# Cross-attention keys and values of two sequences projected in one pass, the second pair kept in DRAM

## The edit

`memory_kv` is called once, in segment 0, for both sequences. Four memory tiles are normed into the 512 columns of `hAC[:, HC]`; the norms of the second sequence's tiles are started there too. Each key block is one group of matmuls of 512 columns instead of 256, evicted in two halves, and there are 8 value tiles instead of 4; every one passes a slot of weight (1, 1). The second sequence's results go into `big`, unused until segment 1, from there to DRAM (`kvkeep`, 1 MB), and are loaded over `kxT` and `vx` in segment 4, after the last cross-attention of the first sequence. The call in segment 4 and its norms are gone. The diff:

```diff
@@ -324,23 +324,22 @@
             return Filler(iter(()), 0, iter(()), 0, totals.get(i))
         return Filler(attention(i), 8 * (4 * (i % NG) + 4) + 2, linear(i, norms), 2 + 4 * (9 if norms else 7), totals.get(i))
 
-    def memory_kv(s, slot, between):
+    def memory_kv(slot, between):
+
         hn = P.n_of("norm2")
         for c in range(4):
             w = P.slab("w_xkv", c * 512)
-            if c < 2:
-                for cb in range(4):
-                    n = P.n_of("kx")
-                    P.add("kx", bank=P.pool(), w=w, s=s, c=c * 4 + cb, xn=hn)
-                    P.release(P.jobs[-1].b, ("kx.act" if cb % 2 == 0 else "kx.dve", n // 2 + 1))
-                    slot(0.5, 0.5)
-                    between(c * 4 + cb)
-            else:
-                for mt in range(2):
-                    n = P.n_of("vx")
-                    P.add("vx", bank=P.pool(), w=w, s=s, t=mt, c=c - 2)
-                    P.release(P.jobs[-1].b, ("vx.act" if mt % 2 == 0 else "vx.dve", n // 2 + 1))
-                    slot(1, 1)
+            for cb in range(4):
+                if c < 2:
+                    P.add("kx", bank=P.pool(), frees=("kx.act",) if cb % 2 == 0 else ("kx.dve",), w=w, c=c * 4 + cb, xn=hn)
+                    n, kind = P.n_of("kx"), "kx"
+                else:
+                    P.add("vx", bank=P.pool(), w=w, t=cb, c=c - 2)
+                    n, kind = P.n_of("vx"), "vx"
+                P.release(P.jobs[-1].b, (kind + (".act" if cb % 2 == 0 else ".dve"), (n + 1) // 2))
+                slot(1, 1)
+                between(c * 4 + cb)
+        P.add("kvsave")
 
     def cross(ci, slot, late):
 
@@ -462,12 +461,16 @@
                 pass
             waits = [3]
         else:
-            for mt in range(2):
-                norm2(3, HC, mt)
+            norm2(3, HC, 0)
+            norm1("mem", 1, 0, 0)
+            norm2(3, HC, 1)
+            norm1("mem", 1, 0, 1)
+            waits = [None, 2, None, 3]
 
         def between():
-            if waits:
-                norm2(1, HC, waits.pop(0))
+            t = waits.pop(0) if waits else None
+            if t is not None:
+                norm2(1 if ci >= 0 else 3, HC, t)
 
         if i < ngrp:
             project_rest(i, between, (lambda: f.slot(1, 0)) if ci < 0 else (lambda: f.slot(0.5, 0)))
@@ -476,33 +479,24 @@
                 P.add("xpre", t=t, at=P.x_last)
         if ci < 0:
             def next_norm(k):
-                if k % 2 == 1:
+                if k % 2 == 1 and k < 8:
                     norm2(0, HA, k // 2)
-                else:
+                elif k < 8:
                     norm1("x", 0, 1, k // 2)
 
-            memory_kv(0, f.slot, next_norm)
+            memory_kv(f.slot, next_norm)
             f.end_attention()
             continue
         cross(ci, f.slot, bool(waits))
+        if i == NG:
+            P.add("kvload", s=1)
         f.settle()
         ws = (P.slab("w_xo", 0), P.slab("w_xo", 512))
         for t in residual("xo", ws, ci, 2):
             f.slot(2 if t < 2 else 0, 0)
-        kv = i < ngrp and i % NG == 0
         for q in range(4):
-            if kv and q == 3:
-                f.settle()
-                for mt in range(2):
-                    norm1("mem", i // NG, 0, mt)
-                up(ci, q, lambda wa, wl: f.slot(wa, 0))
-                for mt in range(2):
-                    norm2(3, HC, mt)
-            else:
-                up(ci, q, f.slot)
+            up(ci, q, f.slot)
             down(ci, q, f.slot)
-        if kv:
-            memory_kv(i // NG, lambda wa, wl: f.slot(wa, 0), nothing)
         P.totals[i] = f.end()
         if i == ngrp - 1:
             P.add("xpre", t=3)
@@ -535,6 +529,7 @@
     gfin_d = dt("gfin", [128, D])
     out_d = dt("out", [nseq, T, D], kind="ExternalOutput")
     wcopy_d = dt("wcopy", [len(P.known), 128, 8, 512], BF16, kind="Internal")
+    kv_d = dt("kvkeep", [128, 8, 512], BF16, kind="Internal")
     dram_w = {"w_in": w_in_d, "w_out": w_out_d, "w_xq": w_xq_d, "w_xkv": w_xkv_d, "w_xo": w_xo_d, "w_up": w_up_d}
 
     def slab_view(name, c0):
@@ -557,7 +552,7 @@
                 "const.dve t5c.dve start.dve xn.dve norm2.dve qp.dve kp.dve ks.dve gp.dve vg.dve gm.dve top.dve "
                 "gate.dve t5.dve ho.dve gq.dve gc.dve gr.dve gn.dve ge.dve gf.dve kx.dve vx.dve op.dve xv.dve xo.dve up.dve "
                 "dn.dve fin.dve "
-                "cst blk aug wgl mask t5in gfin xt w0 w1 w2 k0 k1 k2 out0 out1 out2 out3 x1_0 x1_1 x1_2 x1_3").split():
+                "cst blk aug wgl mask t5in gfin kvs kvl xt w0 w1 w2 k0 k1 k2 out0 out1 out2 out3 x1_0 x1_1 x1_2 x1_3").split():
             S[name] = st.enter_context(nc.semaphore(name.replace(".", "_")))
 
         cst = sb("cst", [128, 448], F32)
@@ -619,6 +614,9 @@
         gstat = sb("gstat", [128, 2, 12], F32)
         kxT = sb("kxT", [128, 8, MEM], BF16)
         vx = sb("vx", [128, 2, D], BF16)
+        big2 = big[:, :, :].rearrange("p a b -> p (a b)")
+        kxT_2 = big2[:, 0:2048].rearrange("p (a b) -> p a b", b=MEM)
+        vx_2 = big2[:, 2048:4096].rearrange("p (a b) -> p a b", b=D)
         qxT = sb("qxT", [128, 2, G], BF16)
         PTx = sb("PTx", [128, 2, G], BF16)
         rtmp = sb("rtmp", [128, 2, G], BF16)
@@ -746,7 +744,7 @@
                     if j.c == 0:
                         e.wait_ge(S["norm2.dve"], j.xn)
                     for k in range(8):
-                        i = e.matmul(bank[:, 0:256], wk[:, k, (j.c % 4) * 128:(j.c % 4 + 1) * 128], hAC[:, HC, k, 0:256],
+                        i = e.matmul(bank[:, :], wk[:, k, (j.c % 4) * 128:(j.c % 4 + 1) * 128], hAC[:, HC, k, :],
                                      start=k == 0, stop=k == 7)
                     i.then_inc(S["kx.pe"], 1)
                 elif j.kind == "vx":
@@ -774,9 +772,11 @@
                         i.then_inc(S["xq.pe"], 1)
                 elif j.kind == "xs":
                     e.wait_ge(S["xq.act"], 2 * (j.n // 2 + 1))
-                    if j.h == 0 and j.g == 0:
-                        e.wait_ge(S["kx.act"], 4 * (j.s + 1))
-                        e.wait_ge(S["kx.dve"], 4 * (j.s + 1))
+                    if j.h == 0 and gi == 0:
+                        e.wait_ge(S["kx.act"], 4)
+                        e.wait_ge(S["kx.dve"], 4)
+                    if j.h == 0 and gi == NG:
+                        e.wait_ge(S["kvl"], 32)
                     for c2 in range(2):
                         i = e.matmul(bank[:, :], kxT[:, 2 * j.h + c2, j.c * 128:(j.c + 1) * 128], qxT[:, c2, :],
                                      start=c2 == 0, stop=c2 == 1)
@@ -787,9 +787,9 @@
                         i = e.matmul(bank[:, :], ones_b[:], PTx[:, mt, :], start=mt == 0, stop=mt == 1)
                     i.then_inc(S["xl.pe"], 1)
                 elif j.kind == "xv":
-                    if j.h == 0 and j.g == 0:
-                        e.wait_ge(S["vx.act"], 2 * (j.s + 1))
-                        e.wait_ge(S["vx.dve"], 2 * (j.s + 1))
+                    if j.h == 0 and gi == 0:
+                        e.wait_ge(S["vx.act"], 4)
+                        e.wait_ge(S["vx.dve"], 4)
                     c0 = (2 * j.h + j.c) * 128
                     for mt in range(2):
                         i = e.matmul(bank[:, :], vx[:, mt, c0:c0 + 128], PTx[:, mt, :], start=mt == 0, stop=mt == 1)
@@ -916,10 +916,11 @@
                     e.copy(S_b[:, :, :], S_f[:, :, :]).then_inc(S["gs.act"], 1)
                 elif j.kind == "kx" and j.n % 2 == 0:
                     e.wait_ge(S["kx.pe"], j.n + 1)
-                    e.copy(kxT[:, j.c, :], bank[:, 0:256]).then_inc(S["kx.act"], 1)
-                elif j.kind == "vx" and j.t == 0:
+                    e.copy(kxT[:, j.c, :], bank[:, 0:256])
+                    e.copy(kxT_2[:, j.c, :], bank[:, 256:512]).then_inc(S["kx.act"], 1)
+                elif j.kind == "vx" and j.t % 2 == 0:
                     e.wait_ge(S["vx.pe"], j.n + 1)
-                    e.copy(vx[:, j.t, j.c * 512:(j.c + 1) * 512], bank[:, :]).then_inc(S["vx.act"], 1)
+                    e.copy((vx, vx_2)[j.t // 2][:, 0, j.c * 512:(j.c + 1) * 512], bank[:, :]).then_inc(S["vx.act"], 1)
                 elif j.kind == "xq":
                     e.wait_ge(S["xq.pe"], j.n + 1)
                     e.activation(qxT[:, j.c, :], bank[:, :], AF.Copy, scale=1.0 / 16).then_inc(S["xq.act"], 1)
@@ -1085,10 +1086,11 @@
                                            ALU.mult).then_inc(S["gf.dve"], 1)
                 elif j.kind == "kx" and j.n % 2:
                     e.wait_ge(S["kx.pe"], j.n + 1)
-                    e.tensor_copy(kxT[:, j.c, :], bank[:, 0:256]).then_inc(S["kx.dve"], 1)
-                elif j.kind == "vx" and j.t == 1:
+                    e.tensor_copy(kxT[:, j.c, :], bank[:, 0:256])
+                    e.tensor_copy(kxT_2[:, j.c, :], bank[:, 256:512]).then_inc(S["kx.dve"], 1)
+                elif j.kind == "vx" and j.t % 2:
                     e.wait_ge(S["vx.pe"], j.n + 1)
```

(15 more changed lines are left out.)

## The program it belongs to

```python
D_MODEL, BATCH, SEQ, MEM_LEN, X_HEADS = 1024, 16, 2048, 256, 4   # D_FF = 4096

    for l in range(DEPTH):                       # DEPTH = 1
        h = rms_norm(x, norm_mix[l])
        proj = h @ w_in[l]                       # queries, keys, values of both head groups, gates
        ...
        x = x + jnp.concatenate([o_a, o_g], axis=-1) @ w_out[l]   # o_a: block-sparse attention, o_g: gated linear attention
        h = rms_norm(x, norm_xattn[l])
        m = rms_norm(mem, norm_mem[l])
        qx = (h @ w_xq[l]).reshape(B, T, X_HEADS, X_HEAD_DIM)
        kx, vx = jnp.split(m @ w_xkv[l], 2, axis=-1)              # what the change is about
        kx = kx.reshape(B, M, X_HEADS, X_HEAD_DIM)
        vx = vx.reshape(B, M, X_HEADS, X_HEAD_DIM)
        s = jnp.einsum('bthd,bmhd->bhtm', qx, kx).astype(jnp.float32) * (X_HEAD_DIM ** -0.5)
        p = jax.nn.softmax(s, axis=-1).astype(vx.dtype)
        ox = jnp.einsum('bhtm,bmhd->bthd', p, vx).reshape(B, T, D_MODEL)
        x = x + ox @ w_xo[l]
        h = rms_norm(x, norm_mlp[l])
        x = x + jnp.square(jax.nn.relu(h @ w_up[l])) @ w_down[l]
    return rms_norm(x, norm_final)
```

## Baseline

| | |
|---|---|
| median of 3 runs | 2350.03 us (2336.81 to 2351.99) |
| profiled execution | 2352.93 us, span 2351.4 us of the slowest core |
| spans of the 8 cores | 2329.7 to 2351.4 us |
| TensorE busy (PE) | 2108.4 us, 90% |
| VectorE busy (DVE) | 1079.0 us, 46% |
| ScalarE busy (ACT) | 1049.6 us, 45% |
| chain that ended last | PE 67%, DMA 11%, ACT 8%, DVE 7%, issue 6% |

### One profiled run, no edit

The page is one execution under the profiler, slowest core; times in us unless marked ns, Lnnn a source line. Parts: engine busy times, 40 slices in busy tenths (PEclk is TensorE's granted clock), DMA queues, the critical chain, the costliest instruction groups (busy, mean ns, idle before and its releaser), DMA issues.

```text
span 2351.4 us, 36435 instructions; the slowest of 8 cores (2329.7 to 2351.4 us)
## 1 busy us (share of the span) xinstructions
PE 2108.4 (90%) x10976; PEld 1005.3 (43%) x10976; DVE 1079.0 (46%) x2074; ACT 1049.6 (45%) x2233; POOL 153.6 (7%) x247
## 2 busy tenths in 40 slices
PE   5679898798999989999898798999999998999898
PEld 2344444344444434444344344444444443444343
DVE  4463454434545245453554335564355534345333
ACT  2544543345454545544342354443644445544312
POOL 2000000000000000000000000000000000000000
PEclk9989999999999999999999999999999999999999
DMA  9779799874776323353244832345133541224233
GB/s 187 110 137 148 128 172 183 206 184 117 171 186 220 110 78 117 107 198 108 99 144 113 236 108 99 135 142 200 54 125 135 173 162 67 94 102 140 108 138 131
DMA packets 104067, 327.73 MB, mean 139 GB/s; under 512 B 7416, under 2 KB 65160, under 8 KB 77648
## 3 DMA queue, kind: packets, MB, share of 16 engines
q0 software_dynamic: 84944, 243.62, 41.3%
q1 hardware_dynamic: 18944, 81.79, 10.0%
HBM read 338.04 MB, written 46.14 MB: 163 GB/s over the span
## 4 chain that ended last, share of the span: by engine, by line
PE 67%; DMA 11%; ACT 8%; DVE 7%; issue 6%; ACTq 0%; DVEq 0%; POOL 0%; SPq 0%; POOLq 0%
PE pbank L817 17%; PE pbank L809 15%; PE pbank L651 7%; PE pbank L763 4%; PE pbank L771 4%; PE pbank L697 4%; PE pbank L801 4%; PE pbank L689 4%; PE pbank L655 2%; DMA sb_wsl<-wcopy 2%; DMA sb_wsl<-w_up 2%; DMA sb_wsl<-w_in 2%; ACT sb_PT L881 2%; ACT sb_xn L838 2%; PE pbank L645 1%
## 5 line engine op out<-in xcount | busy, mean ns | idle before, releaser
L809 PE MATMUL pbank<-sb_hAC,sb_wsl 128*128 128x512 bf16 (+2 forms) x2240 | 491.1, 368 | 41.7 <-DVE sb_hAC L984 32.7
L881 ACT ACTIVATE sb_PT<-pbank 128x512 bf16<-128x512 f32 (+3 forms) x640 | 327.4, 532 | 426.1 <-DVE pbank L1038 341.8
L817 PE MATMUL pbank<-sb_wsl,sb_big 128*128 128x512 bf16 x2048 | 475.8, 380 | 3.5 <-DVE sb_big L1115 2.9
L1107 DVE TENSOR_TENSOR sb_x<-pbank,sb_x 128x512 f32<-128x512 f32 x376 | 257.0, 688 | 272.9 <-PE pbank L817 183.8
L809 PEld LDWEIGHTS pbank<-sb_hAC,sb_wsl 128*128 128x128 bf16 x2240 | 211.5, 99 | 276.0 <-issue 64.4
L817 PEld LDWEIGHTS pbank<-sb_wsl,sb_big 128*128 128x128 bf16 x2048 | 198.3, 98 | 239.3 <-issue 12.3
L697 PE MATMUL pbank<-sb_PT,sb_VA 128*128 128x512 bf16 (+3 forms) x640 | 222.8, 350 | 40.2 <-ACT sb_PT L881 39.9
L1115 DVE TENSOR_TENSOR sb_big<-sb_rtmp 128x512 bf16<-128x512 bf16 x256 | 108.7, 425 | 317.1 <-ACT sb_rtmp L940 316.2
L940 ACT ACTIVATE sb_rtmp<-pbank 128x512 bf16<-128x512 f32 x256 | 151.5, 596 | 224.8 <-PE pbank L809 223.0
L651 PE MATMUL pbank<-sb_hAC,sb_wsl 128*128 128x512 bf16 x1024 | 231.1, 381 | 3.7 <-DMA sb_wsl<-w_in 2.1
L689 PE MATMUL pbank<-sb_QTx,sb_KTx 73*128 73x512 bf16 (+3 forms) x640 | 223.3, 351 | 8.5 <-ACT sb_rtmp L940 5.8
(11 more groups left out here) (130 smaller groups left out, 1885.5 us busy)
## 6 DMA issues: line engine op xcount, KB each, us to landing
sb_wsl<-wcopy POOLq DMA_DIRECT2D x176, 1024.0 KB, 5.2
wcopy<-sb_wsl SPq DMA_DIRECT2D x28, 1024.0 KB, 6.1
out<-sb_x SPq DMA_DIRECT2D x32, 512.0 KB, 4.9
sb_wsl<-w_in POOLq DMA_DIRECT2D x15, 1024.0 KB, 14.2
sb_xt<-x SPq DMA_DIRECT2D x29, 512.0 KB, 5.5
sb_x<-x SPq DMA_DIRECT2D x28, 512.0 KB, 11.2
sb_wsl<-w_up POOLq DMA_DIRECT2D x12, 1024.0 KB, 13.1
sb_wsl<-w_down POOLq DMA_DIRECT2D x12, 1024.0 KB, 16.1
```

What stands on the lines that cost most here:

```text
L809: i = e.matmul(bank[:, c0:c1], wk[:, k, cb * 128:(cb + 1) * 128], hAC[:, HC, k, c0:c1], start=k == 0, stop=k == 7)
L817: i = e.matmul(bank[:, :], big[:, k, tsl], wk[:, k, :], start=k == 0, stop=k == 7)
L881: e.activation(PT[:, j.n % 3, j.c:512], bank[:, j.c:512], AF.Exp).then_inc(S["ex.act"], 1)
L1107: e.tensor_tensor(xs, bank[:, :], xr, ALU.add).then_inc(S[j.kind + ".dve"], 1)
```

## Expected

TensorE was taken to bound the kernel: 2350 - 32 us in segment 4 + 12 us in the first segment = 2330, put at 2329 us for a possibly higher clock; range 2315 to 2343.

## Measured

Run time went down by 1.2%.

The changed kernel took 2322.9 us (median), the kernel before 2351.0 us: ratio 0.9882, 95% interval 0.985 to 0.9915. The forecast was 2329 us, within 2315 to 2343; it gave "within 1%" a chance of 0.56 and "faster by over 1%" 0.40, and the measured 1.2% (interval 0.85 to 1.5%) lies in the second, or at the line between them.

A forecast was written before the change was run, and what follows sets the result against it.

The forecast's parts named there:

- the gain in segment 4: Segment 4, second memory projection and its norms gone: 25.6 us plus about 7 us, some 32 us gained.
- the price of 12 us: First segment: 8 + 7 + 6 + 1 us of work and waits, less 7 hidden and 3 given back, 12 us.
- The projection in segment 4: Second memory projection call: 26.6 us between first matmuls, less about 1 us of attention pieces that stay, so 25.6 us go.
- The norms in segment 4: Two memory norms held ScalarE, TensorE idle 5.83 us for late ReLU evictions; with transposes about 7 us more gained.
- The first segment's norms: Extra memory norms wait for the single buffer of x in the first segment's projection: about 6 us, plus 1 us.
- Keys and values: First segment: wider key matmuls cost 8 us more, doubled value matmuls 7.2 us; keys' extra mostly hidden, values' hardly.
- The hope that denser work keeps the clock higher: First segment: some matmuls may find the clock higher once it is denser, hence 2329 us instead of 2330.
- What is given back behind: Attention and gated linear pieces, spread thinner, should shorten the linear chain's waits behind by some 3 us.
- The save off the path: The 1 MB save was claimed to lie off the path, adding nothing to the sum.
- The load back: The load, which has a whole segment's time, was claimed to lie off the path.

## Afterwards

### Why the prediction was right, and which of its terms were not

The prediction held: 2329 us were forecast, 2322.9 measured, with the gain in segment 4 and a smaller price in the first segments. Main cause: the second memory projection and its norms stood on TensorE's path in segment 4. With nothing but them and the filler order that they forced taken out of the kernel before, it took 2312.9 us, ratio 0.9835 with an interval of 0.9791 to 0.9879 (the whole change: 0.9882). Segment 4 was 39.7 us shorter then (mean of the 8 cores, from its output projection to the next segment), 41.6 us in the changed kernel. The forecast of this term, 32 us, was 8 to 10 us short, and the price of 12 us came to 9.9. That the sum came out within 7 us is in part luck: the first segment's norms and the save cost 12.6 us more than forecast, filler order gave 4.6 us that the forecast had not counted, and two shifts of 4.0 and 5.5 us that no step of the forecast names took most of the excess back.

**The projection in segment 4: 25.6 us forecast, 27.0 to 27.5 measured.** It was read as the stretch between two marks, not as a sum of durations, and so held the waits and the lowered clock. What it consisted of: reading w_xkv from a bfloat16 copy took 8.7 us off that stretch, so about a third was the F32 loads. Their slabs were issued at 1280.5, 1288.9, 1296.0 and 1299.6 us while TensorE consumed one in about 4. The Trainium skill, "DMA: Bandwidth & Descriptors", section "Anatomy of one DMA — SWDGE (gpsimd) path", fits a copy by 2.0 us plus its bytes at 436 GB/s, by our estimate 4.4 us for 1 MB; in the kernel before plain slabs of 1 MB landed in 5.2 us at the median, near that. F32 slabs that become bfloat16 on the way took 11.8 us (w_xkv), 13.1 us (w_up) and 16.1 us (w_down).

**The norms in segment 4: 7 us forecast, 9.5 measured in the two MLP quarters around them, 7.7 over the whole segment.** The mechanism was right: ScalarE waited 9.0 us for memory tiles, and TensorE stood 5.8 us for evictions behind it. With the norms alone left out of the kernel before, the two quarters around them took 69.2 instead of 78.7 us. The 5.8 us of one line and 1 us of transposes are not all: the matmuls behind the wait ran at a lower clock (the up matmuls' busy time in that stretch fell from 31.2 to 29.7 us, the granted clock rose from 0.94 to 0.98). The quarters ahead took 1.4 us more in that kernel, a difference that its single execution does not tell from noise.

**Filler order: nothing forecast, 4.6 us measured.** This step was missing. The linear pieces (steps of the gated linear attention that fill gaps between matmuls) had to be done ahead of the norms, so they stood close and TensorE waited for their chain through VectorE (a wait of 2.5 us that stays when only the norms go). With norms and projection out but the pieces placed as before, the segment took 238.6 us from its output projection on; with the order free 234.1.

**The first segment's norms: 6 us and 1 us of transposes forecast, 13.8 measured.** ScalarE waited 9.4 us for the second memory tile, since the single input buffer is refilled only after the first tile's norm. TensorE waited 9.0 us for the gate and attention evictions behind it. Leaving the two norms out took 13.8 us off this stretch and 11.5 us off the end. Idle time was 8.8 us of the 13.8, more than the 6 of the forecast, and the clock was a term that it lacked: TensorE was granted 0.83 in this stretch with the norms and 1.00 without them (means of the cores), and 0.97 in the kernel before.

**Keys and values: 15 us of work, 7 of them hidden, forecast; the stretch grew by 14.5 us.** This holds filler pieces as well, moved here from the stretches on both sides. Idle time in the keys' stretch fell from 14.9 to 11.2 us, in the values' from 4.6 to 4.2 (means): the keys' extra hid for about half, not for the greater part, the values' not at all, as said. The hope that denser work keeps the clock higher held for six of the eight cores (granted 0.83 to 0.87 from 92 to 132 us, where seven of the eight had 0.71 to 0.80 from 90 to 125 us before), not for two (0.70 and 0.76).

**What is given back behind: 3 us forecast, 7.2 measured.** Segment 1 up to its low-rank gate matmuls took 47.1 us where the kernel before took 54.3, once the save is left out. Of this 4.4 us are idle time (10.2 to 5.8 us); the rest is work, by our reading filler pieces that now stand in segment 0 and are paid for there. That it is the thinner linear pieces that spare the waits was not tried by itself.

**The save off the path: wrong.** It costs 5.8 us in segment 1 (52.9 against 47.1 us without it). Nobody waits for its 1 MB, but SyncE issues it and the copies of weight buffers in the order of the plan, and the save itself waits until the last value tile is evicted. A copy whose slab had landed at 136.5 us went out at 157.6, 0.4 us behind the save; without the save it went out at 133.8 us. Weight loads wait for these copies: the wait for w_out on that core was 8.1 us with the save and 1.6 us without. The load back cost nothing that shows (232.2 against 231.4 us for its segment).

The parts, means of the cores: -4.0 at the start, +13.8 for the norms, -7.3 in the same stretch once the norms are out (27.3 against 34.7 us; half of it idle time, the rest busy time, by our reading filler moved behind), +14.5, -7.2, +5.8 and -5.5 between segment 1's gate matmuls and segment 2 make 9.9 us but for rounding. They are differences between the same marks and must add up; that they do proves no cause.

Two of these terms are not explained. The start is 4 us earlier in all three kernels of the changed form, whether or not norms or save are in it. Some 3.6 us of it lie at the value matmuls of the first group: their wait for a slab of w_in fell from 5.6 to 3.3 us and the 32 matmuls behind it took 8.0 instead of 9.3 us (means). Why that slab comes in time was not found. A load of 512 KB (`gfin`) that went out at 25 us before goes out at 52 us in the changed kernel (core 2), but with the norms left out it goes at 27 us and the start is as early. The 5.5 us in segment 1 also stand in all three (225.9 to 226.9 us), while the kernel before took 232.4 and the four made from it 229.2 to 231.8 us, so a part of them may be noise; TensorE's idle time in its MLP is lower there (5.9 against 10.0 us), mostly waits for F32 slabs of w_up (1.9 against 6.0 us), but what moved these loads was not tried.

### To carry to other kernels

Price a stage that is to go by the distance between the marks on both sides of it, then look one stage ahead for what it forced: an engine held in its order, and filler crowded together to be done in time. These came to 12 us beside the 27.5 us of the stage itself. A transfer that nobody waits for can still be on the path: ask what it waits for itself, and what its engine has to issue behind it. Here a store stood in SyncE's order until its data was ready and held copies that were ready 21 us earlier. And moving a norm with its load from one stage to another moves the hold of ScalarE with it; a tile that is there beforehand should spare it, which was not tried here.

### What the runs showed of the hardware

A copy of 1 MB from a weight buffer to DRAM landed in 3.9 and 4.0 us when no load of F32 weights was under way (core 2: one copy in the kernel before, one in the changed one without the save), and in 8.8 to 11.4 us when one was under way throughout (one copy in the kernel before, three in the changed one). The loads suffer too: the first two of w_out landed in 15.7 us in the changed kernel, where they shared the time with these copies, and in 10.5 us before (means of the 8 cores). In the kernel before, TensorE stood 8.04 us for a slab; the granted clock fell to 0.50 in this wait, that is to 1.2 GHz. The first seven of the 16 matmuls of 512 columns behind it took up to 0.63 us each and the others 0.38 us, so the 16 took 5.02 us where 16 more, a little later and all at 2.4 GHz, took 3.61.
